# A two-layer DeltaNet/GLA trunk: the chunk preparation folded into products, and the modulation products spread over the first layer's DeltaNet rounds

### What is the reference?

```python
mod_ctx = (jax.nn.silu(c_ctx) @ w_ada[l] + b_ada[l])[None, None, :]
mod_lat = (jax.nn.silu(c) @ w_ada[l] + b_ada[l])[:, None, :]
sh1, sc1, g1, sh2, sc2, g2 = jnp.split(mod, 6, axis=-1)
m, st_gla, st_gdn = _mixer(x * (1 + sc1) + sh1, p, s0_gla, s0_gdn, latent)
x = _layer_norm(ALPHA * x + g1 * m, p['ln1_g'], p['ln1_b'])
f = ffn(x * (1 + sc2) + sh2)
...
# gated DeltaNet, per chunk, in both directions
decay = jnp.where(incl, jnp.exp(jnp.where(incl, diff, 0.0)), 0.0)
kb = k * beta[..., None]
lmat = jnp.where(strict, jnp.einsum('bhncd,bhnsd->bhncs', kb, k) * decay, 0.0)
tinv = lax.linalg.triangular_solve(eye + lmat, jnp.broadcast_to(eye, lmat.shape),
                                  left_side=True, lower=True)
u = jnp.einsum('bhncs,bhnse->bhnce', tinv, v * beta[..., None])
w = jnp.einsum('bhncs,bhnsd->bhncd', tinv, kb * jnp.exp(g)[..., None])
qk = jnp.einsum('bhncd,bhnsd->bhncs', q, k) * decay
...
v_new = u_n - jnp.einsum('bhcd,bhde->bhce', w_n, s)
o_n = jnp.einsum('bhcd,bhde->bhce', qg_n, s) + jnp.einsum('bhcs,bhse->bhce', qk_n, v_new)
```

### Which lines change?

The w_ada blocks of layer 0's first third (16 blocks, what x's first modulation needs) stay at the start. The other 80, those of layer 1 among them, move behind layer 0's projection in the weight stream and are multiplied inside the 5 DeltaNet rounds of layer 0, 16 in each round, four after the first product of each of levels 1 to 4. The stationary operand is padded to 32 columns and the 8 products of a block go to four groups of 32 output partitions; ScalarE keeps the result, and small products with a constant add the four groups and turn them. The separate cut by DMA is gone, and the first modulation of x joins the stage that loads the small weights. In the DeltaNet rounds the mask is added in PSUM by a bf16 product, ScalarE takes the exponential straight from PSUM with the row's own sum as its bias, beta is applied as a scalar for each row, the first level's matrix and its transpose are formed with the identity added by a product, and two steps of GpSimd in each round are gone. The decay rows of a round wait for the previous round's `vn` step instead of its `oacc` step.

```diff
+        PER = 512 // P
+        EARLY = 2 * KD
+        ada_blocks = [(l, m) for l in range(DEPTH) for m in range(6 * KD)]
         for l in range(DEPTH):
-            blocks = [(a["w_ada"][l], m * P, P, KD) for m in range(6 * KD)]
-            parts["ada", l] = (sum(map(len, stream)), len(blocks))
-            stream.append(blocks)
...
+            if l == 0:
+                blocks = [(a["w_ada"][i], m * P, P, KD) for i, m in ada_blocks[EARLY:]]
+                parts["late"] = (sum(map(len, stream)), len(blocks))
+                stream.append(blocks)
...
+        class Modulations:
+
+
+            def __init__(self, l, blocks, base, count, rows, banks):
+                self.blocks, self.base, self.rows, self.banks = blocks, base, rows, banks
+                self.groups = count // PER
+                self.kept, self.turned, self.added = (sem(f"ada_{n}_{l}") for n in ("kept", "turned", "added"))
+                self.multiplied = sem(f"ada_multiplied_{l}")
+
+            def products(self, pe, g):
+
+                o = self.banks[g % 2]
+                if g >= 2:
+                    pe.wait_ge(self.added.sem, self.added.at(g - 1))
+                for i in range(PER):
+                    n = self.base + g * PER + i
+                    block_landed(pe, n)
+                    w = ring_view(n % RING, KD)
+                    for k in range(KD):
+                        q = k % 4
+                        ins = nc.tensor.matmul(o[q * CG:(q + 1) * CG, i * P:(i + 1) * P], cond[:, k, :], w[:, k, :],
+                                               start=(k < 4), stop=(k >= 4), skip_group_check=True)
+                    ins.then_inc(ring_used.sem, ring_used.up())
+
+            def keep(self, act, g):
+
+                act.wait_ge(ring_used.sem, ring_used.at(self.base + (g + 1) * PER))
+                if g >= 2:
+                    act.wait_ge(self.turned.sem, self.turned.at(g - 1))
+                nc.scalar.activation(self.rows[g % 2], self.banks[g % 2], ACT.Copy).then_inc(self.kept.sem, self.kept.up())
+
+            def turn(self, pe, g):
+
+                pe.wait_ge(self.kept.sem, self.kept.at(g + 1))
+                for i in range(PER):
+                    ins = nc.tensor.matmul(self.banks[g % 2][:, 2 * i:2 * i + 2], self.rows[g % 2][:, i * P:(i + 1) * P],
+                                           group_sum[:], start=True, stop=True)
+                ins.then_inc(self.turned.sem, self.turned.up())
+
+            def add(self, dve, g):
+
+                i, m = self.blocks[g * PER]
+                dve.wait_ge(self.turned.sem, self.turned.at(g + 1))
+                nc.vector.scalar_tensor_tensor(
+                    out=mods[i][:, m:m + PER, :], in0=self.banks[g % 2][:, 0:2 * PER].rearrange("p (m s) -> p m s", s=2),
+                    scalar=1.0 if m // KD in (1, 4) else 0.0,
+                    in1=pa[:, i, m:m + PER].unsqueeze(2).to_broadcast([P, PER, 2]), op0=ALU.add, op1=ALU.add)\
+                    .then_inc(self.added.sem, self.added.up())
...
+                    for g in range(early.groups):
+                        early.products(pe, g)
+                        if g >= 1:
+                            early.turn(pe, g - 1)
+                    if l == 0:
+                        early.turn(pe, early.groups - 1)
...
+            LATE = {1: 0, 2: 1, 3: 2, 4: 3} if l == 0 else {}
+            late = Modulations(l, ada_blocks[EARLY:] if l == 0 else [], *(parts["late"] if l == 0 else (0, 0)),
+                               rows=[h[:, 0, 0:512], h[:, 1, 0:512]], banks=[bank(3), bank(7)])
+            assert l or late.groups == len(rounds) * len(LATE)
...
-            GROUPS = [("dm", "dmin", "ek"), ("ltb", "lt", "qkm"), ("ti0", "tit0")]
-            behind = [("vb", "kd"), ("kb0", "kb"), ("qg0", "qg1")]
+            GROUPS = [("lt", "m0"), ("tit0",), ("ek",), ("qkm",)]
+            behind = [("kd", "kb"), ("qg0", "qg1")]
             for b in range(LV):
                 GROUPS.append((f"t{b}", f"tt{b}") if b < LV - 1 else (f"tt{b}",))
                 if b < len(behind):
                     GROUPS.append(behind[b])
-            GROUPS += [("vn",), ("oacc", "s0", "s1", "s2", "s3")]
+            GROUPS += [("vn",), ("oacc",), ("s0", "s1", "s2", "s3")]
             DV_ORDER = [(n, s) for group in GROUPS for s in range(2) for n in group]
             DV = {step: i for i, step in enumerate(DV_ORDER)}
-            AC = {n: i for i, n in enumerate(["exp", "eg", "el", "ekx"] + [f"x{b}" for b in range(LV)] + ["wt"])}
-            PO = {n: i for i, n in enumerate(["strict"] + [f"m{b}" for b in range(LV)])}
+            AC = {n: i for i, n in enumerate(["exp", "eg", "el", "ti0", "x0", "ekx"] + [f"x{b}" for b in range(1, LV)] + ["wt"])}
+            PO = {n: i for i, n in enumerate([f"m{b}" for b in range(LV)])}
...
+                    if l == 0:
+                        load_ahead(sp, "late", 0, PER * len(LATE))
...
+                            nc.tensor.matmul(b0.rearrange("p (h c) -> p h c", h=H), ident_half[:],
+                                             outside[:, s:s + 1, :].to_broadcast([P, H, P]), start=True, stop=False,
+                                             skip_group_check=True)
+                            for hd in range(H):
+                                ins = nc.tensor.matmul(b0[:, hd * P:(hd + 1) * P],
+                                                       la[:, t, s * H + hd:s * H + hd + 1].to_broadcast([P, P]),
+                                                       until[:, s, :], start=False, stop=True, skip_group_check=True)
+                            ins.then_inc(tensor_done["decay_rows"].sem, tensor_done["decay_rows"].up())
...
+                            b0 = bank(4 * s)
+                            pe.wait_ge(scalar_done.sem, scalar_done.at(an(r, "exp", s)))
+                            nc.tensor.matmul(b0.rearrange("p (h c) -> p h c", h=H), ident_half[:],
+                                             ident_half[:].unsqueeze(1).to_broadcast([P, H, P]), start=True, stop=False,
+                                             skip_group_check=True)
+                            pe.wait_ge(vector_done.sem, vector_done.at(dn(r, "m0", s)))
                             for hd in range(H):
-                                ins = nc.tensor.transpose(bank(4 * s + 3)[:, hd * P:(hd + 1) * P], B["LT"][:, hd, :], ident[:])
+                                ins = nc.tensor.matmul(b0[:, hd * P:(hd + 1) * P], B["X"][:, hd, :], ident[:],
+                                                       start=False, stop=True, skip_group_check=True)
                             ins.then_inc(tensor_done["turned_l"].sem, tensor_done["turned_l"].up())
...
+                            if b - 1 in LATE:
+                                late.turn(pe, r * len(LATE) + LATE[b - 1])
+                            if b in LATE:
+                                late.products(pe, r * len(LATE) + LATE[b])
...
-                                nc.tensor.matmul(vn(hd), B["TiT"][:, hd, :], B["VB"][:, hd, :], start=(hd < 2), stop=False,
+                                nc.tensor.matmul(vn(hd), B["TiT"][:, hd, :], v_tok[:, t, hd * DK:(hd + 1) * DK],
+                                                 start=(hd < 2), stop=False,
...
-                            act.wait_ge(vector_done.sem, vector_done.at(dn(r, "dmin", s)))
-                            nc.scalar.activation(B["D"], B["D"], ACT.Exp).then_inc(scalar_done.sem, scalar_done.up())
+                            act.wait_ge(tensor_done["decay_rows"].sem, tensor_done["decay_rows"].at(en(r, s)))
+                            if r:
+                                act.wait_ge(vector_done.sem, vector_done.at(dn(r - 1, "qkm", s)))
+                            for hd in range(H):
+                                ins = nc.scalar.activation(B["D"][:, hd, :], bank(4 * s)[:, hd * P:(hd + 1) * P], ACT.Exp,
+                                                           bias=minus_g[:, t, s * H + hd:s * H + hd + 1])
+                            ins.then_inc(scalar_done.sem, scalar_done.up())
...
+                        def ti0(s, t, B):
+                            act.wait_ge(tensor_done["turned_l"].sem, tensor_done["turned_l"].at(en(r, s)))
+                            nc.scalar.activation(B["Ti"], bank(4 * s).rearrange("p (h c) -> p h c", h=H), ACT.Copy)\
+                                .then_inc(scalar_done.sem, scalar_done.up())
...
+                            if b in LATE:
+                                late.keep(act, r * len(LATE) + LATE[b])
+                            if b == 0:
+                                both(ekx)
...
-                            nc.gpsimd.tensor_tensor(B["D"], B["D"], until[:, s:s + 1, :].to_broadcast([P, H, P]), ALU.mult)\
...
-                        def dm(s, t, B):
-                            dve.wait_ge(tensor_done["decay_rows"].sem, tensor_done["decay_rows"].at(en(r, s)))
+                        def lt(s, t, B):
```

(103 more changed lines are left out.)

160 lines of the change are left out of this document (64 added, 96 removed).

### What does the profiler show before the change?

How to read it: one execution, slowest core, us unless ns; L and a number is a source line. 1 busy time by engine, 2 the same in 40 slices (tenths; PEclk the granted TensorE clock), 3 DMA queues, 4 the chain that set the end, 5 groups by cost and what they waited for, 6 DMA issues and landing times. The chain is left out here.

```text
span 3250.2 us, 42600 instructions
## 1 busy us (share of the span) xinstructions
PE 2738.0 (84%) x17720; PEld 2249.5 (69%) x17721; DVE 1117.0 (34%) x1750; ACT 706.9 (22%) x1038; POOL 404.6 (12%) x491
## 2 busy tenths in 40 slices
PE   7899768987599999988997688977579699898873
PEld 6555457877599999864554578876579344798872
DVE  1064136674422222211642466743111000223124
ACT  0123231113322122111232411133111000223122
POOL 5000013231200100100000122311410100111112
PEclk9999979998799999998998889987789899999986
DMA  9522100000122122185121000010557122799872
GB/s 263 148 58 55 39 3 4 1 1 27 39 78 85 53 77 86 40 215 129 52 59 36 1 4 1 1 33 20 180 166 199 54 82 73 197 265 251 225 190 86
DMA packets 535548, 290.64 MB, mean 89 GB/s; under 512 B 22290, under 2 KB 528692, under 8 KB 535347
## 3 DMA queue, kind: packets, MB, share of 16 engines
q1 hardware_dynamic: 519536, 265.42, 30.4%
q0 software_dynamic: 15520, 22.11, 2.0%
q10 hardware_dynamic: 291, 0.10, 0.0%
HBM read 289.56 MB, written 29.36 MB: 98 GB/s over the span
## 5 line engine op out<-in xcount | busy, mean ns | idle before, releaser
L2239 PE MATMUL psum<-h_after,ring 128*128 128x128 f32 (+3 forms) x2816 | 481.9, 335 | 7.0 <-DVE h_after L2329 7.0
L2239 PEld LDWEIGHTS psum<-h_after,ring 128*128 128x128 f32 x2816 | 396.0, 195 | 93.4 <-issue 83.7
L2255 PE MATMUL psum<-u_closing,ring 128*128 128x128 f32 (+3 forms) x1408 | 236.6, 330 | 0.0
L620 PE MATMUL psum<-h_after,ring 128*128 128x512 f32 (+1 forms) x832 | 228.5, 437 | 5.6 <-PEq L510 5.6
L620 PE MATMUL psum<-h_first,ring 128*128 128x512 f32 (+1 forms) x832 | 228.1, 436 | 5.6 <-PEq L510 5.6
L2255 PEld LDWEIGHTS psum<-u_closing,ring 128*128 128x128 f32 x1408 | 193.6, 191 | 42.1 <-issue 41.9
L2335 DVE TENSOR_TENSOR u_closing<-work_closing,psum 128x640 f32<-128x640 f32 x88 | 72.3, 822 | 402.1 <-PE psum L2239 402.1
L620 PEld LDWEIGHTS psum<-h_after,ring 128*128 128x128 f32 x832 | 126.9, 192 | 107.0 <-issue 106.6
L620 PEld LDWEIGHTS psum<-h_first,ring 128*128 128x128 f32 x832 | 126.7, 192 | 106.7 <-issue 106.3
L1686 PE MATMUL psum<-ffn_trunk_high,ffn_weights_high 128*128 128x320 f32 x704 | 162.1, 312 | 33.2 <-DVE ffn_weights_low L2069 33.2
L478 PE MATMUL psum<-ring,cond 128*2 128x128 f32 x1536 | 170.7, 274 | 11.0 <-PEq L1624 10.7
(11 more groups left out here) (531 smaller groups left out, 4428.0 us busy)
## 6 DMA issues: line engine op xcount, KB each, us to landing
ring<-in_w_ada_dram SPq DMA_DIRECT2D x96, 512.0 KB, 7.0
ring<-in_moe_w_gate_dram SPq DMA_DIRECT2D x88, 512.0 KB, 4.8
ring<-in_moe_w_up_dram SPq DMA_DIRECT2D x88, 512.0 KB, 5.2
ring<-in_moe_w_down_dram SPq DMA_DIRECT2D x64, 704.0 KB, 6.9
ring<-in_w_in_dram SPq DMA_DIRECT2D x52, 512.0 KB, 3.8
ring<-in_ffn_w_gate_dram SPq DMA_DIRECT2D x22, 512.0 KB, 3.8
ring<-in_ffn_w_up_dram SPq DMA_DIRECT2D x22, 512.0 KB, 3.8
ring<-in_ffn_w_down_dram SPq DMA_DIRECT2D x16, 704.0 KB, 4.5
```

What stands on the lines that cost most here:

```text
L620: ins = nc.tensor.matmul(psum[0:m, n % 4, c0:c1], w[:, k, :], h[:, k, c0:c1], start=(k == 0), stop=(k == KD - 1))
L2239: ins = nc.tensor.matmul(psum[:, i % 4, c0:c1], w[:, k, :], h[:, k, c0:c1], start=(k == 0), stop=(k == KD - 1))
L2255: ins = nc.tensor.matmul(psum[:, m % 4, c0:c1], w[:, k, :], hidden[k][:, c0:c1], start=(k == 0), stop=(k == FT - 1))
```

### How fast was the old version?

| what | value |
| --- | --- |
| median of 3 runs | 3254.95 us (3251.97 to 3255.81) |
| the profiled execution: its time, its span | 3251.91 us, 3250.2 us |
| PE busy | 2738.0 us (84%) |
| PE weight loads busy | 2249.5 us (69%) |
| DVE busy | 1117.0 us (34%) |
| ACT busy | 706.9 us (22%) |
| POOL busy | 404.6 us (12%) |
| mean granted TensorE clock | 0.911 |
| w_ada products (L478), both layers | 170.7 us busy in 1536 instructions |
| w_ada blocks loaded | 96 of 512 KB |

### What was expected?

Bounds: w_ada's DMA in the modulation stages, a chain of small steps, then PE, in DeltaNet rounds. 88 + 65 + 80 - 60 = 173 us less, near 3082; with 8 us kept back 3090 us, between 3050 and 3150.

### Did it help?

New time over old: 0.9547, so faster.

The changed kernel takes 3106.77 us (median of 3 runs, 3102.97 to 3111.42) against 3254.95 us: 0.9547 of the time before, 95% interval 0.9534 to 0.956, 148.2 us less. The prediction was 3090 us, between 3050 and 3150.

The account below looks back on a forecast made before the run.

Parts of the forecast that it names:

- The start: Start of kernel: 16 w_ada blocks remain instead of 48, GpSimd's constants hold the barrier, projection near 60, 65 us less.
- Layer 1's stage: Layer 1's modulation stage, about 97 us, keeps only the landing of small weights; about 88 us go.
- The fold: DeltaNet rounds: nine preparation steps become about half, with earlier decay rows; 8 us less per round, 80 us for ten.
- The 14.1 us of the prediction: DeltaNet round before the change: time from the decay rows to the first level's product, of a 59 us round.
- The products in the rounds: Layer 0's rounds: 20 groups of 64 matmul instructions added, 3.2 us each plus 3 us for turning products; 60 us.
- The extrapolation from two groups: Block products: 64 output partitions took 0.66 us against 1.13 with 128, so four groups estimated at 0.05 us an instruction.
- The sum of these terms: Whole kernel: 88 + 65 + 80 - 60 = 173 us less, near 3082 us before the reserve.
- the other three terms: Besides the fold: start 65 us less, layer 1's stage 88 us less, products in layer 0's rounds 60 us more.
- later clock dips and ring waits: Reserve of 8 us kept back from the sum near 3082 us, giving 3090 us.

Follow-up runs that it names:

- the fold alone: Kernel before with only the new DeltaNet preparation, modulation left in its two stages, 176 semaphore increments ahead of PE's first product: 3194.95 us against 3253.61, ratio 0.9821.

### Why was the prediction right, and what it left out?

**The main cause of the gain.** Two stages whose only work was multiplying w_ada were cut to what cannot be moved, and the moved products cost little because four groups of 32 output partitions run at the same time. The stages give back 66.3 us at the start and 92.8 us between the layers. The 80 moved blocks cost 55.4 us in layer 0's DeltaNet rounds (2.8 us for four blocks: (63.5 - 52.3) / 4). With all products in one group of partitions, and the copy and the turning products behind them limited to that group, 64 product instructions take 7.17 us instead of 1.95, and the kernel takes 3220.57 us instead of 3106.77: 114 of the 148 us rest on that overlap. The Trainium skill, "TensorE: Matmul & The Clock Gate", Part 3: Packing small matmuls — row/col tiling, says that small products with outputs at different offsets of 32 partitions run concurrently, with 2.38 times for three tiles; these traces agree and show 3.7 times for four.

**The start.** The prediction held that GpSimd's constants, done at 56.9 us, would set the barrier, and that the projection would start near 60 us instead of 125. It starts at 58.5 us, 66.3 us earlier against a forecast of 65. The size was right; that GpSimd alone sets it is not shown. Its constants end at 57.4 us and x's modulation on ScalarE at 57.8, and with the products in one group of partitions, where that modulation ends at 64.2 us, the projection waits until 64.5. The two paths are a near tie.

**Layer 1's stage.** Forecast 88 us less, measured 92.8 (109.1 us to 16.3). Right in kind: only x's modulation and the landing of the small weights remain, and they run side by side.

**The fold.** This is the shortened preparation ahead of each DeltaNet round's levels, with its decay rows started earlier. Forecast 8 us a round, 80 us in all; with the fold alone both layers together are 71.8 us shorter, and layer 1's round went from 59.6 to 52.4 us. The mechanism was right, and its parts were mis-sized. The 14.1 us of the prediction was read from a round that stands apart: from the second direction's decay rows in the second round, where VectorE waits 5.62 us for the DMA of the DeltaNet state, a wait that the fold does not remove (5.68 us in the changed kernel):

```profile
529.89 0.69 DVE L1487 TENSOR_TENSOR u_first<-psum,u_first 128x512 f32<-128x512 f32 x1 [5.62 <-DMA work_first<-in_state_gdn_dram]
```

From the first direction's decay rows to the first level's product it is 11.9 us in each of the last three rounds, and I put it at 6.5 us after the fold; it takes 8.8 (10.45 in the first round, 13.4 before). The products stand in PE's order ahead of what the chain waits for: in the first round decay rows of both directions from 394.84 to 398.8 us, then 2 us of the key products, and VectorE's first step starts at 400.6. Nearly half of the gain is in a place that the prediction did not name: in the last round the two directions' first products used to start 3.4 us apart, each behind a step of GpSimd, and now follow at once. To the end of the second one it was 17.4 us and is 10.9. That is 6.5 of the 7.6 us by which the fold alone shortens the way from one round's decay rows to the next at that point (58.1 to 50.5 us).

**The products in the rounds.** Forecast 60 us, at 0.05 us for an instruction with some idle time filled. Measured 0.03 us for an instruction and 55.4 us in all. The extrapolation from two groups (0.66 us for 8 products against 1.13 us) to four was cautious by 1.2 us for a group of blocks. A level takes 6.1 us with the fold alone, 8.2 us with the products of four blocks and 9.0 us with turning products too, so the turning products cost 0.8 us a group, and little idle time was filled.

**What was left out.** The sum of these terms, 173 us less, was met up to the experts: there the changed kernel is 170.5 us ahead. In part that is luck: the fold was forecast 8 us too high, and the other three terms together 11 us too low. I kept back 8 us "for later clock dips and ring waits"; no such dip shows in the mean granted clock (0.917 against 0.911 before), and the experts, which the change does not touch, took 21.2 us for another reason. So the 3090 us came out close by a reserve that was meant for something else. The place of PE's expert loop in its program decides whether the code of a narrow expert (one of at most 128 tokens) stays loaded from one expert to the next. After the change it does not: 9 packets of 16 KB are fetched for a narrow expert, and PE stands 10 to 13 us ahead of the next expert's first transposes instead of 3.4. With 59 semaphore increments at the start of PE's program the changed kernel takes 3078.71 us and fetches nothing there; with 105 of them the kernel before takes 3278.33 us instead of 3252.32, fetches 9 packets each time, and its expert stage goes from 1009.6 to 1031.8 us. With 197 of them it fetches nothing, so it is not the increments. This is shown from both sides; without these stalls the changed kernel is, at 3078.71 us, below the 3090 us predicted and near the 3082 us of the bare sum.

**Why the place matters, as far as it is known.** One narrow expert is 544 product and 544 weight-load records in the trace (2864.5 to 2933 us of the kernel before), which fits its 264 f32 products at two records of each kind and its 16 transposes at one of each: four instructions for an f32 product and two for a transpose. Counted so, with f32r and bf16 products at two, loop head and narrow body are 1139 instructions; this count and the places that follow are mine, from the programs, and no trace shows them. The loop stands at 96, 4, 37 and 0 within 256 in the four kernels that fetch nothing between narrow experts, and at 201 in the three that do: five blocks of 256 against six, beside the block with the loop's end some 15,000 instructions further on. The Trainium skill, "Runtime: NRT & Kernel Launch", Instruction fetch mechanics, states blocks of 16 KB of 256 instructions and 128 KB for PE, and the packets agree with the block size. It also says that a taken branch out of a window of two blocks forces a fetch; the kernel before repeats a pass of 1088 recorded instructions, more than four blocks, with no instruction packet from 2862 to 3000 us, which contradicts that for PE, and the measurement decides. What the count does not explain is the number nine: it gives six blocks and the loop's end. How much stays loaded, and which blocks are fetched, was not tested. The count leaves out whatever precedes the kernel's own code.

**Open.** Layer 1 gained 37.2 us with the fold alone and 32.2 in the changed kernel; of the 5 us between them 2.7 lie in the four intervals between its rounds (51.7 us a round against 52.4) and 2.1 ahead of them, and neither is explained. Nor are 8.7 us of the expert stage in the kernel before with 197 increments. Of the 28 us that 59 increments gave, 20.9 lie in the expert stage and 2.2 ahead of it, and the rest is between runs.

### What carries over to other kernels?

A stage that does nothing but multiply a streamed weight by a thin operand can be moved at a small price into a stage that is bound by latency, if its outputs can go to different groups of 32 partitions: check the rate of such products first, since here it decided 114 of 148 us. When an untouched stage with run-time branches changes its time, look at its "issue" waits and at the instruction queue in the DMA view before looking for contention, and move the code by some dozens of cheap instructions as a test. Whether the loop over branches stayed loaded hung here on its place: the same loop fetched in some kernels and not in others.

### What did the runs show of the hardware?

- Four groups of 32 output partitions: 64 product instructions of 128 columns in 1.95 us, against 7.17 us in one group. Products to different columns of all 128 partitions: 8 instructions in 1.06 us.
- Between two narrow experts PE ran a pass of 1088 recorded instructions again without an instruction packet (kernel before, 2862 to 3000 us).
- The loop's place in PE's program was worth 21 to 22 us of an expert stage of 1010 us, with the same instructions and data, in two different kernels; a fetch of 9 packets of 16 KB goes with a stall 7 to 9 us longer.
- Semaphore increments on PE ahead of its first product, where it waits for DMA until 15 us, are not free in number: 59 cost nothing at the start, 105 cost 2.5 us, 176 cost 13 us and 197 cost 16 us.
